# A hybrid mixer and MoE encoder: eight-largest router, first expert gathered turned, last output quarter alone, early expert loads reordered

**Profile.** The page is one execution under the profiler, slowest core; times in us unless marked ns, Lnnn a source line. Parts: engine busy times, 40 slices in busy tenths (PEclk is TensorE's granted clock), DMA queues, the critical chain, the costliest instruction groups (busy, mean ns, idle before and its releaser), DMA issues.

```text
span 1389.6 us, 27173 instructions
## 1 busy us (share of the span) xinstructions
PE 1177.1 (85%) x11398; PEld 740.2 (53%) x11398; DVE 517.1 (37%) x1187; ACT 350.4 (25%) x996; POOL 4.0 (0%) x10
## 2 busy tenths in 40 slices
PE   8999999899777777777799999998986776777785
PEld 7788886444333333334487888854443433333343
DVE  3554443553232322322345535335433232232323
ACT  2437630122111111111124467101211111111112
POOL 0000000000000000000000000000000000000000
PEclk9999999999999999999999999999999999899998
DMA  9923364799999999999994233558999999999996
GB/s 338 324 92 122 122 242 182 308 399 420 428 430 425 429 429 429 425 430 426 415 393 146 93 137 126 225 227 344 416 427 428 428 429 427 428 428 429 427 426 259
DMA packets 69029, 467.62 MB, mean 337 GB/s; under 512 B 15145, under 2 KB 19425, under 8 KB 44130
## 3 DMA queue, kind: packets, MB, share of 16 engines
q1 hardware_dynamic: 68370, 465.61, 82.0%
q10 hardware_dynamic: 592, 1.06, 0.2%
HBM read 465.60 MB, written 1.05 MB: 336 GB/s over the span
## 4 chain that ended last, share of the span: by engine, by line
PE 52%; DMA 36%; DVE 6%; issue 3%; ACT 2%; SPq 1%; ACTq 0%; DVEq 0%
DMA late<-in_w_expert_up 33%; PE score L788 14%; PE unit L580 13%; PE unit L577 7%; PE turn L810 3%; DMA ring<-in_w_expert_up 3%; DVE yaT L1791 3%; PE out L731 2%; PE unit L731 2%; PE score L660 1%; PE score L715 1%; PE unit L703 1%; PE turn L703 1%; PE out L715 1%; PE turn L802 1%
## 5 line engine op out<-in xcount | busy, mean ns | idle before, releaser
L788 PE MATMUL score<-late,qT 128*32 128x256 f32 x1792 | 138.6, 473 | 81.0 <-DMA late<-in_w_expert_up 71.3
L1790 DVE TENSOR_SCALAR yaT<-yaT 64x256 f32<-64x256 f32 x64 | 18.3, 285 | 503.7 <-ACT qT L1272 503.7
L580 PE MATMUL unit<-wide,ring 128*128 128x256 f32 x896 | 199.0, 380 | 0.0
L580 PEld LDWEIGHTS unit<-wide,ring 128*128 128x128 f32 x896 | 168.2, 190 | 24.8 <-issue 3.0
L788 PE MATMUL score<-ring,qT 128*32 128x256 f32 x2176 | 138.6, 407 | 50.5 <-issue 46.6
L788 PEld LDWEIGHTS score<-late,qT 128*32 128x32 f32 x1792 | 68.6, 131 | 149.4 <-issue 126.3
L788 PEld LDWEIGHTS score<-ring,qT 128*32 128x32 f32 x2176 | 81.2, 113 | 104.4 <-issue 68.1
L772 PE MATMUL score<-x,ft 128*32 128x256 f32 x1024 | 130.1, 636 | 0.8 <-DVE ft L1745 0.3
L1271 ACT ACTIVATE yaT<-score 64x256 f32<-64x256 f32 x64 | 24.2, 378 | 402.3 <-PE score L788 402.3
L1791 DVE RECIPROCAL yaT<-yaT 64x256 f32<-64x256 f32 x64 | 111.7, 1745 | 2.2
L577 PE MATMUL unit<-ring,wide 128*128 128x256 f32 x448 | 98.8, 380 | 0.8 <-DMA ring<-in_w_in 0.8
(11 more groups left out here) (262 smaller groups left out, 1314.8 us busy)
## 6 DMA issues: line engine op xcount, KB each, us to landing
ring<-in_w_expert_gate SPq DMA_DIRECT2D x34, 2048.0 KB, 18.8
ring<-in_w_expert_up SPq DMA_DIRECT2D x34, 2048.0 KB, 23.2
ring<-in_w_expert_down SPq DMA_DIRECT2D x34, 2048.0 KB, 21.5
late<-in_w_expert_gate SPq DMA_DIRECT2D x28, 2048.0 KB, 18.5
late<-in_w_expert_up SPq DMA_DIRECT2D x28, 2048.0 KB, 23.0
gate<-in_w_expert_down SPq DMA_DIRECT2D x28, 2048.0 KB, 23.4
ring<-in_w_in SPq DMA_DIRECT2D x19, 2048.0 KB, 17.9
ring<-in_w_out SPq DMA_DIRECT2D x4, 2048.0 KB, 8.0
```

Source lines behind the costliest of these rows:

```text
L580: m = pe.matmul(b[:, 256 * a:256 * a + 256], w[:, c, c0 + P * a:c0 + P * a + P], h[:, c, :], start=(c == 0), stop=(c == KC - 1))
L788: m = pe.matmul(part(HB, b)[32 * q:32 * q + 32, :], hs[:, b, c % 2, c // 2, :], (wg, wu)[q // 2][:, c, :].rearrange("p (m j) -> p m j", j= ...
```

**Timings so far.**

- median of 3 runs: 1395.8 us (1393.84 to 1395.89)
- the profiled execution: 1391.4 us, span 1389.6 us
- PE, DVE, ACT busy: 85%, 37%, 25% of the span
- DMA: 467.62 MB, mean 337 GB/s
- chain that ended last: PE 52%, DMA 36%, DVE 6%
- the two routers' last parts: at 250 to 262 us and at 936 to 947 us

**Computes.**

```python
x = x + _mixer(h, ...)                      # merged @ w_out is its last product
h = _rmsnorm(x, ffn_norm_g[l])
# _hier_moe(h):
p_g = softmax(xf @ w_rg + b_rg)             # 4 groups
p_top, g_top = lax.top_k(p_g, 1)
logits_e = einsum('td,gde->tge', xf, w_re) + b_re   # 8 experts in each group
logits_e = logits_e[:, g_top]
w_top, e_top = lax.top_k(softmax(logits_e), 2)      # two experts per token
w_top = w_top / sum(w_top)
# per expert e, on its tokens hb:
(silu(hb @ w_gate[e]) * (hb @ w_up[e])) @ w_down[e] # weighted, summed back by token
```

**Change tried.**

- The router finds the eight largest of 32 masked logits with one instruction and uses the first two; positions are put in by keys, and the eight largest of the keys give both masks. `route` had 15 instructions up to the mask and has 11.
- Expert 0 is gathered with x as the stationary side, so that it comes out turned; ScalarE's copy and two turns on TensorE are left out for it.
- The last half of the output product becomes two quarters of 256 columns; the last quarter is added, turned (2 blocks) and multiplied alone. The buffer of the second half of w_out is released when both quarters are done.
- Three matmuls of 512 columns ahead of the gather, whose results nobody reads, become two of 256.
- The normalisation's root takes fewer VectorE instructions, and ScalarE no longer waits for VectorE's mean.
- Loads (5,0) and (5,1), that is gate and up of expert 5, are issued ahead of (4,2), and (6,0), (6,1) ahead of (5,2).
- In the mixer, the last output of the recurrence is issued in the middle of a product of `up_attn`, and one `silu_unit` is put behind `sink_max`.

```diff
 DEPTH_E = 3
 OVER_E = 28
+TURN_AT = ((0, 0), (0, 4), (1, 0), (1, 4), (1, 6))
+MIXED = ((0, 0, 4), (0, 4, 8), (1, 0, 4), (1, 4, 6), (1, 6, 8))
 LOOP_E = 6
 AHEAD, WIDE = 9, 10
 assert OVER_E % 2 == 0 and LOOP_E % 2 == 0 and LOOP_E < OVER_E < NE - 2
...
-                    wait(sp, "wout_mm", l, n - W_IN_LOADS - 1)
+                    wait(sp, "wout_mm", l, (1, 3)[n - W_IN_LOADS - 2])
...
                 for e, k, used in ((3, 1, ("logit_mm", NT)), (4, 0, ("gu_mm", 1)), (4, 1, ("gu_mm", 1)), (3, 2, ("down_mm", 1)),
-                                   (4, 2, ("down_mm", 2)), (5, 0, ("gu_mm", 2)), (5, 1, ("gu_mm", 2)), (5, 2, ("down_mm", 3)),
-                                   (6, 0, ("gu_mm", 3)), (6, 1, ("gu_mm", 3)), (6, 2, ("down_mm", 4)),
+                                   (5, 0, ("gu_mm", 2)), (5, 1, ("gu_mm", 2)), (4, 2, ("down_mm", 2)), (6, 0, ("gu_mm", 3)),
+                                   (6, 1, ("gu_mm", 3)), (5, 2, ("down_mm", 3)), (6, 2, ("down_mm", 4)),
                                    (7, 0, ("gu_mm", 6)), (7, 1, ("gu_mm", 6)), (7, 2, ("down_mm", 6))):
...
-            def turn_mixed(l, parts):
-                for g in parts:
-                    tt, q = g // 2, g % 2
-                    if g != 1:
-                        wait(pe, "x_mixed", l, (1, 1, 2, 3)[g])
-                    if g >= 2:
-                        wait(pe, "h_in", l, g - 1)
-                    for c in range(4):
-                        m = pe.transpose(TB[q][:, P * c:P * c + P], x[:, tt, P * (4 * q + c):P * (4 * q + c) + P], ident)
-                    inc(m, "turned")
+            def turn_mixed(l, g):
+                tt, c0, c1 = MIXED[g]
+                if g != 1:
+                    wait(pe, "x_mixed", l, (1, 1, 2, 3, 4)[g])
+                if g >= 2:
+                    wait(pe, "h_in", l, g - 1)
+                for c in range(c0, c1):
+                    m = pe.transpose(TB[g % 2][:, P * (c - c0):P * (c - c0) + P], x[:, tt, P * c:P * c + P], ident)
+                inc(m, "turned")
             def turn_raw(l):
...
@@ -690,19 +695,20 @@
                     m = pe.transpose(TB[T][:, P * c:P * c + P], og[:, T, P * c:P * c + P], ident)
                 inc(m, "y_turned")
-            def up_attn(l, i):
+            def up_attn(l, i, halves=range(2)):
                 if i == 0:
                     arrived(l, W_IN_LOADS)
                     wait(pe, "yT_in", l, 1)
                 elif i < 3:
                     wait(pe, "unit_seen", l, UNITS - 2 + i)
                 w = slot3(slot_of(l, W_IN_LOADS), 4, D)
-                for a in range(2):
+                for a in halves:
                     f = P * (2 * i + a)
                     for c in range(4):
                         m = pe.matmul(UA[i][:, 256 * a:256 * a + 256], w[:, c, f:f + P], yaT[:, c, :],
...
@@ -730,15 +736,23 @@
                     for half in halves:
                         m = pe.matmul(ACC[tt][half][:, :], merged[:, c, P * tt:P * tt + P],
                                       w[:, c % 4, 512 * half:512 * half + 512], start=(c == 0), stop=(c == KC - 1))
-                    if (tt, half) == (1, 1) and c % 4 == 3:
+                    if c == KC - 1:
+                        inc(m, "wout0_mm")
+            def mix_quarters(l, quarters, chunks):
+                for c in chunks:
+                    w = slot3(slot_of(l, W_IN_LOADS + 2 + c // 4), 4, D)
+                    for q in quarters:
+                        m = pe.matmul(LAST_Q[q - 2], merged[:, c, P:2 * P], w[:, c % 4, 256 * q:256 * q + 256],
+                                      start=(c == 0), stop=(c == KC - 1))
+                    if c in (3, KC - 1):
                         inc(m, "wout_mm")
-                    if (tt, half) != (1, 1) and c == KC - 1:
-                        inc(m, "wout0_mm")
             def logits(l, tt, chunks=range(KC)):
                 for c in chunks:
-                    if c % 4 == 0:
-                        wait(pe, "h_in", l, 2 * tt + c // 4 + 1)
+                    if (tt, c) in TURN_AT:
+                        wait(pe, "h_in", l, TURN_AT.index((tt, c)) + 1)
                     if tt == 0 and c == 0:
                         wait(pe, "wr_in", l, 1)
                     m = pe.matmul(LB[tt][:, 0:GROUPS + NE], rawT[:, c, P * tt:P * tt + P], wr[:, c, :],
...
@@ -746,11 +760,8 @@
                     if c == KC - 1:
                         inc(m, "logit_mm")
-            def stay_warm(l):
-                wait(pe, "x_mixed", l, 3)
-                for _ in range(3):
-                    pe.matmul(OB[1][:, :], ident, const[:, 0:512], start=True, stop=True)
+            def stay_warm(n):
+                pe.matmul(OB[1][:, 0:n], ident, const[:, 0:n], start=True, stop=True)
             def places(l, tt):
...
@@ -772,6 +783,14 @@
                         m = pe.matmul(part(GB, 0)[32 * q:32 * q + 32, :], sel[:, b, tt, :],
                                       x[:, tt, :].rearrange("p (f c) -> p c f", c=KC)[:, 2 * q:2 * q + 2, :],
                                       start=(tt == 0), stop=(tt == NT - 1))
+                return m
+            def first_tokens(tt):
+                for c in range(KC):
+                    at = P * (c % 2) + SLOTS * (c // 2)
+                    m = pe.matmul(part(GB, 1)[:, at:at + SLOTS], x[:, tt, :].rearrange("p (f c) -> p c f", c=KC)[:, c, :],
+                                  sel[:, 0, tt, :], start=(tt == 0 and c == 0), stop=(tt == NT - 1), skip_group_check=True)
                 return m
             def rows_turn():
...
@@ -1013,25 +1033,29 @@
                 mix_out(l, 0, (0, 1))
                 mix_out(l, 1, (0,), range(4))
-                turn_mixed(l, (0, 1))
+                turn_mixed(l, 0)
+                turn_mixed(l, 1)
                 mix_out(l, 1, (0,), range(4, KC))
                 logits(l, 0)
-                mix_out(l, 1, (1,), range(4))
-                turn_mixed(l, (2,))
-                mix_out(l, 1, (1,), range(4, 6))
+                mix_quarters(l, (2, 3), range(4))
+                turn_mixed(l, 2)
+                mix_quarters(l, (2,), range(4, 6))
                 places(l, 0)
-                mix_out(l, 1, (1,), range(6, KC))
+                mix_quarters(l, (2,), range(6, KC))
+                mix_quarters(l, (3,), range(4, 6))
                 logits(l, 1, range(4))
-                turn_mixed(l, (3,))
-                logits(l, 1, range(4, KC))
-                stay_warm(l)
+                turn_mixed(l, 3)
+                mix_quarters(l, (3,), range(6, KC))
+                logits(l, 1, range(4, 6))
+                turn_mixed(l, 4)
+                logits(l, 1, range(6, KC))
                 wait(pe, "sel_first", l, 1)
-                gather(0, range(1))
+                first_tokens(0)
+                stay_warm(256)
                 places(l, 1)
                 wait(pe, "sel_in", l, 1)
-                inc(gather(0, range(1, NT)), "gather_mm")
-                wait(pe, "rows_in", l, 1)
-                inc(rows_turn(), "rows_turned")
+                inc(first_tokens(1), "gather_mm")
+                stay_warm(256)
                 for e in range(LOOP_E):
                     expert(l, e, e % 2, loaded(l, e), first=(e == 0), second=(e == 1))
                 with pe.Fori(0, (OVER_E - LOOP_E) // 2) as i:
...
                 inc(square(x[:, 1, 0:512], ogf[:, 0:512], ssh[:, 0:1]), "squares")
                 route_exp(l, 0)
-                wait(act, "x_mixed", l, 3)
-                inc(square(x[:, 1, 512:D], ogf[:, 512:D], ssh[:, 1:2]), "squares")
-                wait(act, "mean_in", l, 5)
-                wait(act, "squares", l, 4)
-                inc(A(rs1[:, 1:2], ssh[:, 1:2], ACT.Ln, scale=1.0 / D, bias=rs0[:, 0:1]), "root_log")
+                for q in (2, 3):
+                    wait(act, "x_mixed", l, q + 1)
+                    inc(square(x[:, 1, 256 * q:256 * q + 256], ogf[:, 256 * q:256 * q + 256], ssh[:, q - 1:q]), "squares")
+                wait(act, "mean_in", l, 1)
+                wait(act, "squares", l, 5)
+                inc(A(rs1[:, 1:2], ssh[:, 2:3], ACT.Ln, scale=1.0 / D, bias=rs0[:, 0:1]), "root_log")
                 wait(act, "root_log", l, 5)
                 inc(A(rs1[:, 1:2], rs1[:, 1:2], ACT.Exp, scale=-0.5), "root")
                 route_exp(l, 1)
...
@@ -1142,10 +1167,13 @@
                 A(gexp[:, tt, :], gexp[:, tt, :], ACT.Exp, accum_out=psum_g[:, tt:tt + 1])
                 inc(A(e2[:, tt:tt + 1], e2[:, tt:tt + 1], ACT.Exp), "e2exp")
-            def root(l, k, a, b):
-                wait(act, "mean_in", l, k)
-                inc(A(rs1[:, a:b], rs0[:, a:b], ACT.Ln), "root_log")
+            def root(l, k, a, b, n):
+                if k in (2, 3):
+                    wait(act, "osq", l, k - 1)
+                else:
+                    wait(act, "squares", l, 1 if k == 1 else 2)
+                inc(A(rs1[:, a:b], ss[:, a:b], ACT.Ln, scale=1.0 / n, bias=eps), "root_log")
                 wait(act, "root_log", l, k)
```

(110 more changed lines are left out.)

**Effect.** Change in run time: +0.51%.

The changed kernel took 1403.1 us (median of 7 runs, 1399.95 to 1406.9), the kernel before beside it 1395.9 us (7 runs, 1393.84 to 1399.81). The ratio is 1.0051, with an interval of 1.0032 to 1.0070: slower by 7 us. Single executions of either kernel differ by some us. The two profiled ones lie 13.8 us apart (spans 1389.6 and 1403.4 us), as the one of before was a quick one and the one of after was not, so stretches of the two traces are compared with each other and not their spans.

A forecast was written before the change was run, and what follows sets the result against it. Bound by the weight stream over most of each expert stage, paced by expert 0's start: 2.5 us saved in the second layer, 3.9 in the first, 0.3 elsewhere, in sum 6.7, giving 1389.1 us, between 1384.5 and 1394.

The forecast's parts named there:

- the start of expert 0 sets the pace of the stage: Both layers' expert stages: only how much earlier expert 0 starts counts; all after it moves by that.
- the reordered loads can't pass this point: Expert weight loads: the new order fills small holes before gate of expert 7 is issued, and is given nothing.
- The router itself: Router, first instruction to mask, 3.64 us for 15 instructions: four fewer save 1.0 us.
- The way from the last add to it: Last add to router, 3.4 us: about 2.1 with one quarter, but 0.8 of work moves ahead, leaving 0.5 saved.
- these two steps: Last add to mask: 0.5 us saved on the way to the router and 1.0 us in it.
- the turned gather saves 0.95: Between the gather's copy and gate and up of expert 0: of 1.55 us about 0.6 stays, 0.95 is saved.
- The way to the other side: Start of both expert stages: fewer matmuls lower the clock, gate and up doubles from 3.88 us, 1399 us; slower given 0.03.
- The first layer's extra 1.4 us: First layer, mask at 256.83 to slots' product at 258.28: idle matmuls at a lower clock; most of 1.4 us goes.

**Why the prediction was wrong.**

The forecast was 1389.1 us, a gain of 6.7; the kernel became slower by 7 us, outside the range.

**The main cause is the turned gather of expert 0.** Its stationary side is every eighth f32 column of x. Half of it took 3.99 us where the old half took 1.11. In program order its first half and a short idle matmul stand ahead of the product of the slots, which so started 1.8 us after the mask was ready, and TensorE's granted clock fell to 0.50 within the gather, so that gate and up of expert 0 took 5.8 to 6.1 us instead of 3.9. With the old gather put back alone the kernel took 1397.8 us instead of 1403.1, ratio 1.0009 instead of 1.0051 to the kernel before; the turned gather alone in the kernel before made it 1412.4 us, 17 us slower.

How the time goes with the start of the experts shows in the way from the last add of a router to the first load that the running loop issues. These are the loads before and after:

```profile
328.58 0.35 SPq L462 DMA_DIRECT2D late<-in_w_expert_gate  x1
...
1014.18 0.37 SPq L462 DMA_DIRECT2D late<-in_w_expert_gate  x1
```

```profile
333.25 0.35 SPq L468 DMA_DIRECT2D late<-in_w_expert_gate  x1
...
1026.63 0.36 SPq L468 DMA_DIRECT2D late<-in_w_expert_gate  x1
```

In the kernel before the way was 78.9 and 77.7 us long in the two layers. The table has how much longer the sum of both was, in one execution of each kernel, and the ratio of the medians:

| kernel | way, us more than before | ratio |
|---|---|---|
| the turned gather alone in the kernel before | 13.5 | 1.0124 |
| full change | 9.7 | 1.0051 |
| full change, three long idle matmuls put back | 8.7 | 1.0063 |
| full change, turned gather on neighbouring columns | 1.1 | 1.0020 |
| full change, old gather put back | -0.3 | 1.0009 |
| full change, old gather and long idle matmuls put back | -3.6 | 1.0004 |
| the kernel before, a second execution | 1.6 | |

The ways and the times go together, but not one for one: what is gained at the start isn't all seen in the time, and of the 17 us of the first row 13.5 stand in the way.

**What was right.** That the start of expert 0 sets the pace of the stage: gate of expert 7 is issued only when expert 5 is through, and it came 12.45 us later in the second layer, of which 5.4 us arose there. That the reordered loads can't pass this point: they filled a hole at 285 us and left a larger one at 322 us, where the DMA share fell from 0.99 to 0.68; no run changed the order alone. The router itself: 11 instructions took 2.7 us instead of 3.6, where 1.0 less had been forecast. The way from the last add to it took 2.2 us instead of 3.4; the last add of the first layer came 0.4 us later, so the mask was ready 1.9 us sooner there, where these two steps had been given 1.5.

**The step that failed** is "the turned gather saves 0.95". In its place, from the mask to the start of expert 0 it took 7.9 us in the second layer instead of 3.8. The forecast counted the copy by ScalarE and the two turns that go, and took the gather itself as unchanged at 1.1 us a half. A half is 8 f32 products with a stationary side of 128 columns, each printed as 2 instructions. The profile before had the price of such a load, in the product with the router's weights (the first row), beside half of the old gather (the second):

```profile
938.73 1.08 PE L744 MATMUL unit<-wr,wide 128*128 128x36 f32 x8 [0.85 <-DVE wide L1513]
...
942.40 1.11 PE L772 MATMUL score<-x,ft 128*32 128x256 f32 x8
```

A stationary side of 128 neighbouring columns with 36 moving ones took 1.08 us for x8, and x8 there is only 4 products. So 16 of them are about 2.1 us, already 1 us more than the old half, even without the stride. With neighbouring columns instead of every eighth one the first half took 1.95 us, and the kernel 1398.0 us, ratio 1.0020. The stride thus made 4 to 5 us of the loss.

The page before also gave a sign of what the stride costs, on the moving side. The old gather moves every eighth column of x, the down product moves neighbouring columns, in instructions of the same size:

```profile
L772 PE MATMUL score<-x,ft 128*32 128x256 f32 x1024 | 130.1, 636 | 0.8 <-DVE ft L1745 0.3
...
L810 PE MATMUL turn<-ring,ft 128*32 128x256 f32 x1088 | 66.7, 382 | 9.2 <-ACT ft L1281 5.0
```

16 instructions of the old gather took 2.03 us, 32 of the down product 1.93.

The Trainium skill, "SBUF — State Buffer", section "Door 1: The DMA port swizzle", says that SBUF has lines of 16 bytes, that accesses to the same line go at full rate, and that each access that crosses to a new line pays, so that 4 f32 are as far as one strides for free. A stride of 8 f32 puts each element in a line of its own, and the trace agrees: at full clock a load cost 0.24 us (3.78 for 16, with the long idle matmuls put back) against 0.12 (1.95 for 16).

**The way to the other side was named, and its mechanism is there, but it isn't the main cause.** The clock was to fall because fewer matmuls stand ahead of expert 0. Both parts of the change let it fall. With the turned gather it fell between the start of the gather and expert 0 in both layers, whatever the idle matmuls: with the three long ones put back into the changed kernel 3.5 and 4.7 us behind the start of the gather instead of 1.5 and 2.1, and the time stayed at 1403.9 us. With the old gather and the short idle matmuls it fell too, just ahead of expert 0 (gate and up 5.2 and 6.2 us). With the old gather and the long ones, gate and up took 3.8 to 3.9 us in both layers of all three executions, two of them of the kernel before. The mean granted clock of an execution, of which every run has one, goes the same way: its median is 0.950 with the full change, 0.954 with the old gather put back, 0.959 with the long idle matmuls put back as well, and 0.960 to 0.961 before. But in time the idle matmuls are not shown to count: 1395.4 and 1397.8 us with and without them, ratios 1.0004 and 1.0009, with intervals that overlap.

**A mis-sized term, and one that was missing.** The first layer's extra 1.4 us, for idle matmuls in the way of the slots' product at a lower clock, was read from a single execution: in a second one of the same kernel the clock stayed up there, and 1.5 us of this kind stood in the second layer instead. And even with both faults mended the kernel was not faster (1395.4 us, ratio 1.0004, 0.9985 to 1.0023), though 3.6 us were gained in its two starts. The forecast had no term for TensorE's pauses in the code behind the expert loop. Two executions of the kernel before had 1.43 and 1.48 us of them in the first layer, at the same instruction, and none over 1 us at that place in the second; the mended kernel had 2.9 and 5.9 us. That they take the rest of the gain is argued from the traces; no run changed the pauses alone. Nor is it one part of the change that brings them: with the turned gather alone they were 2.3 and 4.3 us, and the mended kernel, which has the old one, had them as well. Their cause stays open.

**What to carry to other kernels.**

- A product is not the same price with its sides exchanged: count stationary loads, their columns and their stride. Take the price from a row of the same form and the same stride, and count instructions per product (two for f32 here) before dividing.
- Work that isn't needed yet must not stand ahead of work that is: the first half of the gather was free while it was 1.1 us long, and at 4 us it pushed the slots' product behind the mask.
- Busy is not warm: a stretch that the profile shows as fully busy can lose the clock. Look at the granted clock in windows of 2 us around any rebuilt stretch, and in more than one execution: the kernel before lost it in the first router in one execution and in the second router in the other.

**What the runs showed of the hardware.**

- TensorE's granted clock fell from 1.00 to 0.50 while the engine counted as busy 2.00 of 2.00 us, on f32 products of 128 stationary and 32 moving columns. It fell in matmuls of 512 moving columns as well: in the kernel before, at 252 to 254 us, with 2.00 of 2.00 us busy and a clock of 0.68, then 0.50. The Trainium skill, "TensorE: Matmul & The Clock Gate", section "What's actually happening", says that a monitor in hardware gates the clock by how busy the engine has recently been; the busy time of this profile was no guide to what it saw.
- At full clock a stride of 8 f32 doubled the loads of a stationary side (16 in 3.78 us, without it in 1.95). At the lower clock it hardly mattered: 3.97 us with and 3.60 without it.
- On the moving side the same stride went with as large a difference: an instruction of 256 columns took 0.64 us with it (the old gather) and 0.38 without (the down product), and they came every 0.13 and every 0.06 us. These are two products of one kernel; no run changed this stride alone.
- TensorE paused for 1.4 to 5.9 us without a wait on another engine, in straight code behind the expert loop: at the same instruction and with nearly the same length in two executions of one kernel, and elsewhere, with a larger sum, in each changed one.
- An eight-largest of 32 values took VectorE 0.20 us, the plain maximum of 32 took 0.19.
